# Where the weights of a streaming-encoder block begin to arrive in 2 MB transfers with rows of 16,384 B

## The diff under test

`WIDE_FROM` is group 24 (block 48, the output gate's first) and was group 80 (block 160, in the third slice of gate and up). The 56 groups from 24 to 79 become 28 transfers of 2 MB from `wide`; `weights` holds 26 groups on each core where it held 82, `wide` holds 74 pairs and held 46. The number of bytes, their order in the stream and the products stay.

```diff
@@ -74,7 +74,7 @@
 B_DOWN = B_FF + SLICES * KT
 BLOCKS = B_DOWN + KF
 GROUPS_W = BLOCKS // 2
-WIDE_FROM = (B_FF + 2 * KT) // 2
+WIDE_FROM = B_MO // 2
 WIDE_TO = GROUPS_W - 2
```

## The program it belongs to

```python
h = rms_norm(x, norm1_w[l])
x = x + mixer(h, l, w_in[l], conv_w[l], conv_b[l], i_bias[l], f_bias[l], m_norm_w[l],
              q_norm_w[l], k_norm_w[l], lambda_q1[l], lambda_k1[l], lambda_q2[l],
              lambda_k2[l], a_norm_w[l], w_out[l])
h = rms_norm(x, norm2_w[l])
x = x + swiglu(h, w_gate[l], w_up[l], w_down[l])
...
def mixer(...):
    proj = h @ w_in
    m_qk, m_v, m_o, m_i, m_f, a_q, a_k, a_v = jnp.split(proj, split_idx, axis=-1)
    ...
    hm = rms_norm(hm.transpose(0, 2, 1, 3), m_norm_w).reshape(B, S, -1) * jax.nn.sigmoid(m_o)
    ...
    return jnp.concatenate([hm, ha.astype(hm.dtype)], axis=-1) @ w_out

def swiglu(h, w_gate, w_up, w_down):
    return (jax.nn.silu(h @ w_gate) * (h @ w_up)) @ w_down
```

## Baseline

| | us |
|---|---|
| median of 3 runs | 564.9 |
| these runs, lowest and highest | 562.84, 589.68 |
| profiled execution, its own time | 568.03 |
| its span on the slowest core (core 6) | 566.3 |
| spans of all cores | 562.4 to 566.3 |

### One profiled run, no edit

How to read it: one execution, slowest core, us unless ns; L and a number is a source line. 1 busy time by engine, 2 the same in 40 slices (tenths; PEclk the granted TensorE clock), 3 DMA queues, 4 the chain that set the end, 5 groups by cost and what they waited for, 6 DMA issues and landing times.

```text
span 566.3 us, 5172 instructions; the slowest of 8 cores (562.4 to 566.3 us)
## 1 busy us (share of the span) xinstructions
PE 457.6 (81%) x2236; PEld 222.4 (39%) x2236; DVE 90.8 (16%) x205; ACT 91.1 (16%) x178; POOL 4.6 (1%) x19
## 2 busy tenths in 40 slices
PE   3999999999999999797767685776856677756776
PEld 3667669983866663331212121221211122211221
DVE  1454337475031001100000000000000000000000
ACT  3365345333515210200000000000000000000000
POOL 3000000000000000000000000000000000000000
PEclk9999999999999999899788889887899889898888
DMA  8999999999999999999999999999999999999992
GB/s 227 331 335 335 339 332 327 333 333 317 329 344 336 333 342 337 329 344 345 331 338 341 334 338 336 343 343 337 337 337 344 337 334 344 337 337 339 339 332 93
DMA packets 19462, 185.39 MB, mean 327 GB/s; under 512 B 2160, under 2 KB 2544, under 8 KB 3056
## 3 DMA queue, kind: packets, MB, share of 16 engines
q1 hardware_dynamic: 19296, 184.82, 97.3%
q10 hardware_dynamic: 144, 0.25, 0.3%
HBM read 184.80 MB, written 0.26 MB: 327 GB/s over the span
## 4 chain that ended last, share of the span: by engine, by line
PE 68%; DMA 16%; another core or an unknown queue 12%; ACT 1%; DVE 1%; issue 1%; DVEq 0%; ACTq 0%
PE bank L378 39%; DMA spare<-wide 15%; PE bank L494 5%; PE bank L506 5%; PE bank L418 3%; PE bank L421 3%; PE bank L422 3%; PE bank L450 2%; PE bank L404 2%; PE bank L384 1%; DMA xn<-x_win 1%; PE bank L406 1%; PE bank L407 1%; PE bank L395 1%
## 5 line engine op out<-in xcount | busy, mean ns | idle before, releaser
L378 PE MATMUL bank<-ring,work 128*64 128x512 f32 x688 | 178.6, 664 | 66.9 <-DMA ring<-wide 62.4
L378 PEld LDWEIGHTS bank<-ring,work 128*64 128x64 f32 x688 | 50.9, 151 | 187.1 <-issue 104.1
L378 PE MATMUL bank<-spare,work 128*64 128x512 f32 x192 | 53.4, 703 | 25.0 <-DMA spare<-wide 25.0
L821 ACT ACTIVATE work<-bank 128x256 f32<-128x256 f32 x11 | 4.2, 384 | 256.3 <-PE bank L378 256.3
L378 PEld LDWEIGHTS bank<-spare,work 128*64 128x64 f32 x192 | 15.2, 160 | 61.6 <-issue 33.4
L876 DVE TENSOR_TENSOR w_lo<-ring,w_hi 128x1024 fp32r<-128x1024 f32 (+1 forms) x32 | 30.3, 955 | 33.3 <-ACT w_hi L687 33.1
L1110 DVE TENSOR_TENSOR work<-work,bank 128x256 f32<-128x256 f32 x11 | 4.6, 421 | 167.1 <-ACT work L821 167.1
L687 ACT ACTIVATE w_hi<-ring 128x1024 fp32r<-128x1024 f32 (+1 forms) x32 | 26.3, 842 | 24.8 <-PE bank L422 18.3
L378 PE MATMUL bank<-ring,taps 128*64 128x512 f32 x128 | 29.7, 600 | 0.0
L494 PE MATMUL bank<-pt,xn 128*128 128x256 f32 x128 | 28.7, 382 | 0.0
L418 PE MATMUL bank<-w_hi,ht_hi 128*128 128x512 f32 x64 | 26.2, 409 | 1.4 <-DVE w_lo L876 1.4
(11 more groups left out here) (192 smaller groups left out, 312.3 us busy)
## 6 DMA issues: line engine op xcount, KB each, us to landing
ring<-weights SPq DMA_DIRECT2D x74, 1024.0 KB, 24.9
ring<-wide SPq DMA_DIRECT2D x35, 2048.0 KB, 51.9
spare<-wide SPq DMA_DIRECT2D x11, 2048.0 KB, 51.4
spare<-weights SPq DMA_DIRECT2D x8, 1024.0 KB, 18.0
xn<-x_win SPq DMA_DIRECT2D x4, 512.0 KB, 16.9
out_part<-work SPq DMA_DIRECT2D x2, 128.0 KB, 1.8
par<-consts ACTq DMA_DIRECT2D x1, 240.0 KB, 7.9
```

The costliest lines, as they stand in the source:

```text
L378: mm = pe.matmul(dst[halves[h], :], lhs, w[:, NG * h:NG * (h + 1)], start=first, stop=last, skip_group_check=True)
```

## Expected

The stream of weights was taken to set the end, by when its last byte lands. From the 564.9 us median, −2.1 us (row rate) and +1.0 us (idle engines at pair 36/37) gave 563.8 us; range 560.0 to 568.5.

## Measured

The kernel needs nearly the same time, 0.36% more.

| | before | after |
|---|---|---|
| median of 21 runs each, us | 563.65 | 564.03 |
| ratio (95% interval) | | 1.0036 (1.0018 to 1.0053) |
| profiled execution's span, slowest core, us | 566.3 | 562.9 |

The account below looks back on a forecast made before the run.

Parts of the forecast that it names:

- The bound: Whole kernel: the stream of weights sets the end, by when its last byte lands; TensorE is slower only until 250 us.
- Nowhere else: DMA share was to fall under 1.00 for a few microseconds at 125 to 128 us and at no other place.
- gap: At pair 36/37, waiting for its second slot leaves the average DMA engine idle: 1.0 us more.
- The backlog: At the issue of pair 36/37, the last DMA engine still has 2.6 us of group 35 before it.
- The start: Time from issue to first data, bounded by the output's 128 KB transfers: at most 1.4 us, so data at 126.9.
- The middle between 0 and 2.0 us: At pair 36/37, idle time of the average engine, taken as 1.0 us.
- Carried to the end: The 1.0 us lost at pair 36/37 stays lost, as nothing after 250 us makes it up.
- rate: Groups 24 to 79: rows of 16,384 B stream at 338 GB/s and not 334, 2.1 us less; bounds 0 and 3.1.
- the other short places: Pairs 48/49, 56/57 and 60/61 have more cover, at the tightest 5.3 us at pair 60/61; costed at nothing.
- A: Rival: the rate is not the row's, no gain, the 1.0 us loss stays, 565.9 us; chance 0.38 with B.
- B: Rival: gain and loss both small or equal, nothing to be seen, 564.9 us; chance 0.38 together with A.
- C: Rival: 2 MB transfers start slower, the queue runs dry at several places, 572 us; chance 0.05, 0.03 over 2%.

Follow-up runs that it names:

- experiment 11: Kernel before with single transfers, but groups 60 and 61 wait for group 47 to be used up, some 5 us later; ratio 1.0076 against the kernel before.
- experiment 9: Kernel before (wide from group 80) with two of three partial products of each key block left out; ratio 0.9993 against the kernel before.
- experiment 2: The changed kernel run again without edit, beside the kernel before on one chip; ratio 1.0020.
- experiment 1: The kernel before run again without edit, for a second profile on the same chip; ratio 1.000.
- experiment 10: Changed kernel (wide from group 24) with two of three partial products of each key block left out; ratio 0.9974 against the kernel before.
- experiment 4: Groups 24 to 79 stay single 1 MB transfers, but the even one waits for the odd one's slot; ratio 1.0047 against the kernel before.
- experiment 3: Changed kernel, but groups 34 to 39 stay single transfers with their own waits; ratio 0.9990 against the kernel before.
- experiment 8: Kernel before with all transfers single 1 MB ones but one pair, group 170; ratio 1.0072 against the kernel before.

## Looking back

### Why the prediction was wrong

**The bound** was read rightly. The stream of weights sets the end: with a gap of 4.9 us the time rose by 4.3 (experiment 11), with TensorE relieved it did not fall beyond its interval (experiment 9).

**The place and the mechanism of the loss** were right: pair 36/37, issued at 122.8 to 125.4 us, waits for its second slot and the queue runs dry. "Nowhere else" was not: on cores 0 and 1 pair 60/61 left 1.1 and 1.0 us idle.

**The step that failed is the term "gap", 1.0 us.** It was mis-sized by two of its inputs, and by how it was averaged.
- The backlog: "the last of the 16 DMA engines then has 2.6 us of group 35 before it". This is core 6 of one execution. Over its eight cores group 35 lands 1.9 to 4.7 us after the issue of group 37, 3.0 in the mean; in the second profile of the same kernel it is 0.1 to 1.7, 1.1 in the mean. Core 6 there, groups 35 and 37:

```profile
L307 SPq DMA_DIRECT2D ring<-weights x1: 327/327/327, 112.8 to 112.8; - x1
...
DMA to landing us min/median/max: 13.1/13.1/13.1
...
L307 SPq DMA_DIRECT2D ring<-weights x1: 328/328/328, 124.4 to 124.4; - x1
```

Group 35 has landed at 125.9 us, 1.5 us after the issue. Between the two profiles TensorE's moment moved by 0.4 us in the mean (124.2 and 123.8), and the stream was 2.3 us further on (127.2 and 124.9). In the changed kernel's profile the backlog is 0.5 to 2.7 us, 1.8 in the mean. A short place of a queue is the difference of two times, the stream's and TensorE's, and only TensorE's was steady from run to run.
- The start: "at most 1.4 us". It took 1.0 us on core 3 and 2.0 us on core 2, and much the same in nearly every pair of cores (last section). Of the 2.4 us idle in the mean, 0.8 lie before the issue, where the prediction had at most 0.6 for its earliest engine, and 1.6 behind it.
- The middle between 0 and 2.0 us was an average over the engines of one core. The metric takes the slowest core, and in this execution that core's gap was 4.1 us.

In its place the runs show 2.3 to 2.6 us idle in the mean; by bytes, 2.5 us of stream in the mean over the cores (experiment 2). On core 2 of the changed kernel's profile, against the mean rates of experiment 1, it is (333.6 − 260) x 15 and (331.5 − 300) x 15, 1.58 MB or 4.7 us. "Carried to the end" holds for the slowest core; the mean core keeps 0.4 to 0.6 of it.

**The term "rate", 2.1 us, was too large.** Measured 1.1 us with cover everywhere (experiments 9 and 10), 1.5 us between experiments 4 and 2, both with wide intervals; on the mean of the eight cores the two are 1.1 ± 0.6 and 1.3 ± 0.5 us. The difference of 334 and 338 GB/s in the earlier trace rows mixed the rows' size with the stage, as the lower bound had said: on the second profile of the kernel before, single transfers already run at 341.8 GB/s from 145 to 180 us. The Trainium skill, DMA: Bandwidth & Descriptors, in its section on why small descriptors are slow, names a fixed overhead per packet; the estimate of 1.0 us from it was nearer to the 1.1 us measured than the difference of two stretches.

**The sum.** −2.1 + 1.0 becomes, for the slowest core, −1.1 + 2.5 = +1.4 us by the runs; +2.0 was measured, and +1.1 in experiment 2. For the mean core it is −1.3 + 1.4 = +0.1, which is what experiment 2 shows. The forecast had the gap at 1.0 for a core, not far from the mean core's 1.4, and missed what the slowest one adds to it.

**Issues that are no longer made, TensorE's wait for both groups of a pair, and the other short places** were costed at nothing. For the first two that holds. The cover of pair 60/61 does not: with the stream already late from the first gap it is enough while TensorE keeps its clock (share 0.998 from 195 to 205 us in experiment 2), not on the two cores at a granted clock of 0.81 (1.1 and 1.0 us), and without the first gap (experiment 3) 0.55 us are idle.

**The rivals.** A (no gain of the rows, +1.0 us) and B (equal terms, 0) lie nearest to the measured +2.0; neither describes what happened. C's slower start is there, on one core of each pair, but it is no matter of the 2 MB: single transfers of 1 MB start as late (experiment 4). In the range, "the 1.5 us by which single runs differ (562.84 against 564.9)" is 2.1 us; with it the range would have begun at 559.7, and nothing here hangs on that.

No version that computes the whole result beat the kernel before. The best, experiment 3, cannot be told from it.

### What to carry to other kernels

When a transfer is merged with its neighbour, it waits for the later of two buffers; look for the one moment at which the queue behind is shortest, since a single dry moment of a stream that bounds the kernel is at best made up in part: here the slowest core lost about the mean idle time, the mean core about half of it. Size such a moment from several executions and for the slowest core, because it is a small difference of two large times. Merging paid where the queue was long (experiments 8 and 10): the kernel before switches after the last short place, and moving the switch to any of three earlier groups gained nothing.

### What the runs showed of the hardware that was not expected

**Two cores restart as a pair.** In all kernels with a gap, one core of each of the pairs 0/1, 2/3, 4/5 and 6/7 has half of its DMA engines at work again 1.0 to 1.2 us after the slot came free and the other only after 2.0 to 2.9 us; this holds for 23 of 24 pairs in six profiled executions (in one pair the longer was 1.7 us). The slower one is each time the one that frees its slot later, by its own time from its first instruction. The time of the issue alone divides them nearly as well: at this place all late restarts were issued at 123.7 us or later, and 17 of the 20 early ones before 123.7. So the pair is the likelier reading and not the only one. In the run of one pair alone, cores 0 to 7 are idle 1.8, 3.4, 1.6, 2.5, 3.4, 1.5, 4.3 and 2.0 us of the 7 us from 121 on. The DMA rows of cores 6 and 7 in that run, 0.3 us to a slice from 119 us, show it. The pair goes at 125.5 us on core 6, and the row fills again at 127.4; on core 7 it goes at 123.3 and the row fills at 124.1:

```profile
DMA  9998999879873111110000020000991194959995
```

```profile
DMA  9979998787531200098762389898999999998799
```

The Trainium skill, HBM Reference, Specifications, says that two cores share one memory domain. That the neighbour, already at work again, keeps the second one back would fit with it; no run here let one core of a pair pause alone, so it is not shown.
